# Expert gate and up products with the weights stationary, transposed rows taken ahead of the down product, and a loop without tests

**Trace summary.** How to read it: one execution, slowest core, us unless ns; L and a number is a source line. 1 busy time by engine, 2 the same in 40 slices (tenths; PEclk the granted TensorE clock), 3 DMA queues, 4 the chain that set the end, 5 groups by cost and what they waited for, 6 DMA issues and landing times. The chain is left out here.

```text
span 2845.0 us, 32921 instructions
## 1 busy us (share of the span) xinstructions
PE 2515.7 (88%) x12051; PEld 1571.1 (55%) x12051; DVE 784.1 (28%) x1523; ACT 493.2 (17%) x1315; POOL 485.7 (17%) x574
## 2 busy tenths in 40 slices
PE   6999998999779999869816999979779999999996
PEld 4446655888566676647514666634334444444443
DVE  2016442555355655424420000001221111111110
ACT  1101111333024444423200000001100000000000
POOL 1035121343130000100030000011102112211221
PEclk8999999999569999979958999989879999999998
DMA  4010300000220000056255000032258888888894
GB/s 130 30 59 30 127 2 0 1 1 1 63 32 1 1 1 1 13 151 172 68 148 148 30 1 1 0 128 77 107 198 312 313 310 309 318 312 303 310 318 127
DMA packets 186148, 331.25 MB, mean 116 GB/s; under 512 B 32901, under 2 KB 82318, under 8 KB 185822
## 3 DMA queue, kind: packets, MB, share of 16 engines
q1 hardware_dynamic: 160118, 293.08, 30.4%
q0 software_dynamic: 15472, 28.89, 3.6%
q10 hardware_dynamic: 10432, 7.57, 0.9%
HBM read 307.48 MB, written 51.37 MB: 126 GB/s over the span
## 5 line engine op out<-in xcount | busy, mean ns | idle before, releaser
L2385 PE MATMUL psum<-f_W,f_xT 128*128 128x512 f32 x1024 | 450.6, 598 | 17.0 <-DVE f_xT L2431 16.0
L2385 PEld LDWEIGHTS psum<-f_W,f_xT 128*128 128x128 f32 x1024 | 193.0, 191 | 255.8 <-issue 254.6
L1918 PE MATMUL psum<-hT,x_wg 128*128 128x344 f32 x768 | 227.8, 455 | 20.7 <-DMA x_wg<-w_in 20.7
L419 PE MATMUL psum<-w,hT 128*128 128x512 f32 (+3 forms) x576 | 225.5, 552 | 7.1 <-DMA w<-w_in 7.1
L2395 PE MATMUL psum<-f_W,f_aT 128*128 128x512 f32 x512 | 225.0, 592 | 1.2 <-DVE f_aT L2446 1.2
L1918 PEld LDWEIGHTS psum<-hT,x_wg 128*128 128x128 f32 x768 | 146.8, 191 | 97.5 <-DMA x_wg<-w_in 20.8
L419 PEld LDWEIGHTS psum<-w,hT 128*128 128x128 f32 (+1 forms) x576 | 103.6, 182 | 122.7 <-issue 107.6
L419 PE MATMUL psum<-hT,w 128*128 128x344 f32 x576 | 168.9, 454 | 0.0
L2395 PEld LDWEIGHTS psum<-f_W,f_aT 128*128 128x128 f32 x512 | 97.2, 190 | 123.4 <-issue 123.4
L1491 ACT ACTIVATE a_P<-psum,a_nmax 128x512 f32<-128x512 f32 (+4 forms) x256 | 123.0, 494 | 168.5 <-DVE a_nmax L1420 109.2
L2435 DVE TENSOR_TENSOR f_a<-f_sg,psum 128x512 f32<-128x512 f32 x32 | 22.0, 689 | 460.7 <-ACT f_sg L2416 460.7
(11 more groups left out here) (481 smaller groups left out, 3429.6 us busy)
## 6 DMA issues: line engine op xcount, KB each, us to landing
f_W<-w_gate SPq DMA_DIRECT2D x32, 2048.0 KB, 14.2
f_W<-w_up SPq DMA_DIRECT2D x32, 2048.0 KB, 20.3
f_W<-w_down SPq DMA_DIRECT2D x32, 2048.0 KB, 9.5
k_stage<-cache_nsa SPq DMA_DIRECT2D x128, 192.0 KB, 2.6
w<-w_in SPq DMA_DIRECT2D x6, 2048.0 KB, 7.9
x_wg<-w_in SPq DMA_DIRECT2D x8, 1024.0 KB, 13.7
x<-x_prompt SPq DMA_DIRECT2D x8, 512.0 KB, 4.4
o_x<-x_prompt SPq DMA_DIRECT2D x8, 512.0 KB, 4.3
```

The lines of the kernel that those rows point to most:

```text
L419: ins = nc.tensor.matmul(PS[i % 4][0:m_rows, 0:n], lhsT, rhs, start=(k == 0), stop=(k == KD - 1))
L1918: ins = nc.tensor.matmul(PS[b + i][:, 0:n], wg[q % 3][:, k, i, c:c + P], hT[:, k, t0:t0 + n], start=(k == 0), stop=(k == KD - 1))
L2385: ins = nc.tensor.matmul(PS[bank][:, :], xT[par][:, k, :], w[par][:, k, :], start=(k == 0), stop=(k == KD - 1))
```

**Old kernel.**

- median of 3 runs (2845.04 to 2850.43): 2845.91 us
- profiled execution, its own time: 2846.74 us
- its span in the trace: 2845.0 us
- TensorE busy: 2515.7 us (88%)
- gate and up products (L2385), 1024 matmuls: 450.6 us busy, 17.0 us idle ahead of them
- down products (L2395), 512 matmuls: 225.0 us busy, 1.2 us idle ahead of them
- DMA rate in the expert loop, 2200 to 2800 us: 311 GB/s

**Task.**

```python
def expert_block(args):
    xb, e = args
    return (jax.nn.silu(xb @ w_gate[e]) * (xb @ w_up[e])) @ w_down[e]
...
return jnp.zeros((M, D), h.dtype).at[s_tok].add(out[dest] * s_w[:, None])
```

**Change tried.** The gate and up products now have the 128 x 128 tiles of the weights stationary and the 128 transposed rows moving: for each of the four column groups of `w_gate` and `w_up`, eight matmuls of 128 columns. The result stands in PSUM already transposed, so `a` and its transposes go, and SiLU and product write `aT` directly (two buffers). TensorE transposes the rows of block b+1 right after gate and up of block b, ahead of down of b-1; ScalarE and VectorE copy them out ahead of copying the output. The first 32 blocks run in a loop without tests. The diff is cut by lines that only rename or drop semaphores.

```diff
@@ -43,7 +43,6 @@
 MAXBLK = 48
 MAXOVER = 16
 ROUND = 12582912.0
-MINBLK = 32
 
 
 Q0, KC0, VC0, KS0, VS0, KW0, VW0, NG0 = 0, 512, 640, 768, 896, 1024, 1152, 1280
@@ -2272,15 +2271,15 @@
         counts_opened = sem("counts_opened")
         wg, wu, wd, gu_loaded, d_loaded, load_gate_and_up, load_down = weights
 
-         aT_done, down_done, out_act, out_dve, out_free, scale_ready) = ([sem(n + str(i)) for i in range(2)] for n in (
+         down_done, out_act, out_dve, out_free, scale_ready) = ([sem(n + str(i)) for i in range(2)] for n in (
         T = Region(L, A_HT, A_CONST)
         x = [T(f"f_x{i}", [P, D]) for i in range(2)]
         xT = [T(f"f_xT{i}", [P, KD, P]) for i in range(2)]
-        sg, a = T("f_sg", [P, FE]), T("f_a", [P, FE])
-        aT = T("f_aT", [P, 4, P])
+        sg = T("f_sg", [P, FE])
+        aT = [T(f"f_aT{i}", [P, 4, P]) for i in range(2)]
         out = [T(f"f_out{i}", [P, D]) for i in range(2)]
         scale = [T(f"f_scale{i}", [P, 8]) for i in range(2)]
         gidx, sidx = (L.at(f"f_idx{i}", A_W + 98304 + 416 + 32 * i, [P, 2, 2], I32) for i in range(2))
@@ -2292,19 +2291,35 @@
 
             nothing = lambda *a: None
             first, tail, rest = first or nothing, tail or nothing, rest or nothing
-            n = engine.value_load(blocks[0:1, MAXBLK:MAXBLK + 1], min_val=MINBLK, max_val=MAXBLK)
+            n = engine.value_load(blocks[0:1, MAXBLK:MAXBLK + 1], min_val=NE, max_val=MAXBLK)
             first(0, 1, 1, 0)
             rest(0, 1, 1)
-            with engine.Fori(0, MAXBLK // 2) as i:
-                for par, b, number in ((1, 2 * i + 1, i + 1), (0, 2 * i + 2, i + 2)):
-                    with engine.If(b < n):
-                        first(par, number, i + 2, b)
-                    if tail is not nothing:
-                        with engine.If(b < n + 1):
-                            tail(1 - par, i + 1)
-                    if rest is not nothing:
+
+            def step(b, par, i):
+                first(par, i + 1 if par else i + 2, i + 2, b)
+                tail(1 - par, i + 1)
+                rest(par, i + 1 if par else i + 2, i + 2)
+
+            with engine.Fori(0, NE // 2 - 1) as i:
+                step(2 * i + 1, 1, i)
+                step(2 * i + 2, 0, i)
+            step(NE - 1, 1, NE // 2 - 1)
+            with engine.If(n < NE + 1):
+                tail(1, NE // 2)
+            with engine.If(n > NE):
+                with engine.Fori(NE // 2, MAXBLK // 2) as i:
+                    for par, b, number in ((0, 2 * i, i + 1), (1, 2 * i + 1, i + 1)):
                         with engine.If(b < n):
-                            rest(par, number, i + 2)
+                            first(par, number, i + 1 + par, b)
+                        if tail is not nothing:
+                            with engine.If(b < n + 1):
+                                tail(1 - par, i + par)
+                        if rest is not nothing:
+                            with engine.If(b < n):
+                                rest(par, number, i + 1 + par)
+                if tail is not nothing:
+                    with engine.If(n > MAXBLK - 1):
+                        tail(1, MAXBLK // 2)
             return n
 
         @block.sync
@@ -2317,7 +2332,7 @@
             sp.sem_inc(counts_opened, 1)
 
             def load(par, u, u_next, b):
-                if isinstance(b, int):
+                if isinstance(b, int) and b == 0:
                     return
                 e = sp.value_load(blocks[0:1, bass.ds(b, 1)], min_val=0, max_val=NE - 1)
                 sp.wait_ge(gu_done[par], u)
@@ -2381,29 +2396,24 @@
                 pe.wait_ge(xT_dve[par], u)
                 pe.wait_ge(gu_loaded[par], 32 * u)
                 for w, bank in ((wg, 2), (wu, 3)):
-                    for k in range(KD):
-                        ins = nc.tensor.matmul(PS[bank][:, :], xT[par][:, k, :], w[par][:, k, :], start=(k == 0), stop=(k == KD - 1))
+                    for c in range(4):
+                        for k in range(KD):
+                            ins = nc.tensor.matmul(PS[bank][:, c * P:(c + 1) * P], w[par][:, k, c * P:(c + 1) * P], xT[par][:, k, :], start=(k == 0), stop=(k == KD - 1))
                 ins.then_inc(gu_done[par], 1)
+                transpose_rows(1 - par, u_next)
 
             def down(par, u):
-                pe.wait_ge(aT_done[par], u)
+                pe.wait_ge(a_done[par], u)
                 pe.wait_ge(d_loaded[par], 16 * u)
                 pe.wait_ge(out_act[1 - par], u + par)
                 pe.wait_ge(out_dve[1 - par], u + par)
                 for half in range(2):
                     for k in range(4):
-                        ins = nc.tensor.matmul(PS[5 + half][:, :], aT[:, k, :], wd[par][:, k, 512 * half:512 * half + 512], start=(k == 0), stop=(k == 3))
+                        ins = nc.tensor.matmul(PS[5 + half][:, :], aT[par][:, k, :], wd[par][:, k, 512 * half:512 * half + 512], start=(k == 0), stop=(k == 3))
                 ins.then_inc(down_done[par], 1)
 
-            def transposes(par, u, u_next):
-                transpose_rows(1 - par, u_next)
-                pe.wait_ge(a_done[par], u)
-                for k in range(4):
-                    ins = nc.tensor.transpose(PS[4][:, k * P:(k + 1) * P], a[:, k * P:(k + 1) * P], C["ident"])
-                ins.then_inc(atp_done[par], 1)
-
             transpose_rows(0, 1)
-            each_block(pe, gate_and_up, down, transposes)
+            each_block(pe, gate_and_up, down)
 
         @block.scalar
         def _(act):
@@ -2414,6 +2424,7 @@
             def silu(par, u, u_next, b):
                 act.wait_ge(gu_done[par], u + 1)
                 nc.scalar.activation(sg[:, :], PS[2][:, :], ACT.Silu).then_inc(silu_done[par], 1)
+                copy_rows(1 - par, u_next)
 
             def copy_out(par, u):
                 act.wait_ge(out_free[par], u)
@@ -2422,7 +2433,7 @@
                 nc.scalar.activation(out[par][:, 0:512], PS[5][:, :], ACT.Copy, scale=scale[par][:, 0:1]).then_inc(out_act[par], 1)
 
             copy_rows(0, 1)
-            each_block(act, silu, copy_out, lambda par, u, u_next: copy_rows(1 - par, u_next))
+            each_block(act, silu, copy_out)
 
         @block.vector
         def _(dve):
@@ -2432,7 +2443,8 @@
 
             def times_up(par, u, u_next, b):
                 dve.wait_ge(silu_done[par], u)
-                nc.vector.tensor_tensor(a[:, :], sg[:, :], PS[3][:, :], ALU.mult).then_inc(a_done[par], 1)
+                nc.vector.tensor_tensor(aT[par][:, :, :].rearrange("p k n -> p (k n)"), sg[:, :], PS[3][:, :], ALU.mult).then_inc(a_done[par], 1)
+                copy_rows(1 - par, u_next)
 
             def copy_out(par, u):
                 dve.wait_ge(out_free[par], u)
@@ -2440,13 +2452,8 @@
                 dve.wait_ge(down_done[par], u + 1)
                 nc.vector.tensor_scalar(out[par][:, 512:1024], PS[6][:, :], scale[par][:, 0:1], None, ALU.mult).then_inc(out_dve[par], 1)
 
-            def copies(par, u, u_next):
-                copy_rows(1 - par, u_next)
-                dve.wait_ge(atp_done[par], u)
-                nc.vector.tensor_copy(aT[:, :, :], PS[4][:, :].rearrange("p (k n) -> p k n", k=4)).then_inc(aT_done[par], 1)
-
             copy_rows(0, 1)
-            each_block(dve, times_up, copy_out, copies)
+            each_block(dve, times_up, copy_out)
 
 
 def load_constants(nc, L, table):
```

More of the change, by code:

```diff
@@ L2273, in block_experts @@
         wg, wu, wd, gu_loaded, d_loaded, load_gate_and_up, load_down = weights
-        (x_loaded, stored, gidx_ready, sidx_ready, tp_done, xT_act, xT_dve, gu_done, silu_done, a_done, atp_done,
-         aT_done, down_done, out_act, out_dve, out_free, scale_ready) = ([sem(n + str(i)) for i in range(2)] for n in (
-             "x_loaded", "stored", "gidx", "sidx", "tp", "xT_act", "xT_dve", "gu", "silu", "a", "atp",
-             "aT", "down", "out_act", "out_dve", "out_free", "scale"))
+        (x_loaded, stored, gidx_ready, sidx_ready, tp_done, xT_act, xT_dve, gu_done, silu_done, a_done,
+         down_done, out_act, out_dve, out_free, scale_ready) = ([sem(n + str(i)) for i in range(2)] for n in (
+             "x_loaded", "stored", "gidx", "sidx", "tp", "xT_act", "xT_dve", "gu", "silu", "a",
+             "down", "out_act", "out_dve", "out_free", "scale"))
         T = Region(L, A_HT, A_CONST)
```

**Predicted.** TensorE paces the expert loop and would now wait for gathered rows: the period grows from 22.70 to 28.8 us, 6.1 more, about 183 us over some 30 blocks, giving 3030 us, range 2995 to 3105.

**Outcome.**

| | before | after |
|---|---|---|
| median | 2847.8 us (4 runs) | 3075.49 us (4 runs, 3073.61 to 3077.69) |
| ratio | | 1.08, 95% interval 1.0781 to 1.0819 |
| span of the profiled execution | 2845.0 us | 3076.0 us |
| period of the expert loop, mean of 29 blocks | 22.70 us | 30.66 us |

The period is the time from one transposition of gathered rows to the next. Up to the first of them, the start of the expert stage, the two executions need 2088.9 and 2090.0 us; the stage itself and the end of the kernel take 756.1 and 986.0 us. So 229.9 of the 231.0 us between the spans lie there.

A forecast was written before the change was run, and what follows sets the result against it.

The forecast's parts named there:

- The rows land 21.0 us after a down product: Expert loop: gather issued at +14.0 takes 7.0 us; TensorE wants its rows at +14 to +15.6 and must wait.
- The form costs little: Expert loop, gate and up: 128 half-width products take at most 15.6 us a block against 14.0, hidden in the wait.
- Without the wait the block would fall to 22 or 23 us: Expert loop on TensorE: were nothing else moved, dropping four product transposes and a half-microsecond gap gives about 22 to 23 us.
- Behind the wait stand 0.9 us of transposes and 6.9 us of down product: Expert loop on TensorE: eight transposes and the down product follow the rows' landing; period 28.8 us, 6.1 more.
- the loss was named, up to 3 us: TensorE, idle 6 us in each block, may be granted less clock for a while, adding up to 3 us each.
- the 183 of the sum: Expert loop: about 30 blocks wait for gathered rows, their period 6.1 us longer, 183 us in all.
- The loop without tests gives back tenths of a block on GpSimd: Expert loop on GpSimd: a loop with fewer tests may return some tenths per block.

**Why the prediction was right, and where it fell short.**

The prediction said slower, 3030 us with a range of 2995 to 3105; the kernel took 3075.49. The main cause of the outcome is the one it named: the transposes of the gathered rows were moved ahead of the down product, while GpSimd still gathers those rows only after it has stored the output of an earlier block. With this order alone put into the old kernel it took 3082.1 us in one run; with the order alone taken back in the changed kernel it took 2854.1 us, and with the order kept but the gather issued some 8 us earlier 2838.8 us.

- **The rows land 21.0 us after a down product, and TensorE must wait for them.** Right: in the changed kernel it is 20.87 us on average, over 26 blocks, until the transposes start, and they waited 30 times behind the first block, 6.3 us on average.
- **The form costs little and disappears in the wait.** Right: the 128 small matmuls of a block take 14.4 us (at most 15.6 were predicted) against 13.8 for the 32 wide ones. They are a quarter as wide, 128 columns against 512, and not half, as the prediction calls them; its sum used 128 columns. The Trainium skill, in "TensorE: Matmul & The Clock Gate", section "Architectural detail: the array is 16× 32×32, not 1× 128×128", says that TensorE can pull a weight load ahead of matmuls that are still in flight. The trace agrees: a load lasts 193 ns on average, yet a matmul with its load follows every 14.39 / 128 = 0.112 us.
- **Without the wait the block would fall to 22 or 23 us, as four transposes and a gap go away.** Inside the range, but the reason was wrong for the old order: with the order put back, the block took 23.27 us, against 22.70 before. The transposes of the product had stood in the time in which the rows are copied out of PSUM, and without them that time is a gap of 1.0 us. Only with the rows transposed early and there in time does the gap close: with the gather issued earlier, the blocks that wait for no weights take 22.1 us, and with the waits for weights it is 22.60 on average.
- **Behind the wait stand 0.9 us of transposes and 6.9 us of down product, a period of 28.8 us.** This is the term that was mis-sized. It took the full clock; the loss was named, up to 3 us, and stood in the range but not in the sum. Measured, these two steps take 9.86 us: the clock falls to 1.2 GHz in the wait and comes back 3.1 to 5.6 us into the work. With the wait filled by matmuls they took 7.79 us and the period was 28.75 us, against 28.8 predicted. Over 29 blocks the period of 30.66 us makes (30.66 - 22.70) x 29 = 231 us, of which (28.75 - 22.70) x 29 = 175 us are the order and 55 us the clock. The other terms are small and in part cancel: the order's 175 us are 8 less than the 183 of the sum, the end of the kernel gave back 8, and the first and the last blocks cost 7. So 55 - 8 - 8 + 7 = 46 us, which is the distance from 3030 to 3075 but for a microsecond.
- **The loop without tests gives back tenths of a block on GpSimd.** It did so, 0.2 us: the gather is issued 13.8 us after the down product, not 14.0, on average over 26 blocks. From the landing of the store to the issue of the gather it is 1.44 us in the three kernels that have the new loop and this order on GpSimd, and 1.61 in the two with the old one. Its real gain lies elsewhere and was not foreseen: at the end. From the end of GpSimd's last issue of a store to the end of the span the kernel before takes 2845.0 - 2827.35 = 17.7 us and the changed one 3076.0 - 3066.58 = 9.4 us. The old loop always makes the steps for 48 blocks, and 16 of them are empty here; the old kernel with the order alone changed, which keeps that loop, takes 17.5 us as well, and the changed kernel with the order put back 9.4. Once the last store has landed, GpSimd still has to pass 42 compare-and-branch instructions in the old loop, which takes 9.0 us with the register work between them, and 2 in the new one, 0.9 us; the other engines are through sooner. These 8 us are why the latter is only 7 us slower than before, although its period is 0.57 us longer.

The two rows that show the end, the last store issue of before and of after:

```profile
2825.80 1.55 POOL L2360 DMA_INDIRECT out_y_sample<-f_out,f_idx  x1 [0.30 <-issue]
```

```profile
3065.03 1.55 POOL L2375 DMA_INDIRECT out_y_sample<-f_out,f_idx  x1 [0.31 <-issue]
```

On the clock, the Trainium skill, in "TensorE: Matmul & The Clock Gate", section "HAM oscillation — how this bites in real kernels", describes a matmul kernel whose wait for each tile's data sends the clock down every time, so that each tile starts cold. The trace agrees: 6.2 us of idle time, then a granted clock of 0.50 in the transposes, in the block looked at; in each block behind a full wait the eight transposes took 1.97 us instead of 1.04; and where the wait was filled it stayed at 1.00.

**What to carry to other kernels.**

In a software pipeline, a step moved earlier on one engine moves the deadline of everything that feeds it. Before moving it, follow its operand back to the engine that brings it and look at what that engine waits for first. Here the gather had 1.7 us to spare and was wanted 8.3 us earlier (14.4 instead of 22.7 us after the down product). With its issue moved as well, the kernel took 2838.8 us: the loss of 8% is gone, and of the 8.6 us gained on the kernel before, 6.6 are the shorter end of the loop. The new order and form bring little there, since the weights then set the period (22.60 us against 22.70).

Price a new wait with what stands behind it at the lower clock. An engine that idles for some microseconds in each period does not resume at full speed, and here that was a quarter of the whole loss (55 of 228 us).

When a bundle of changes is timed, its parts can hide each other: the form costs 0.56 us a block where nothing waits, the loop gains 8 us once, and neither can be read from the total, where the wait covers the one and outweighs the other.

**What the runs showed of the hardware that was not expected.**

- TensorE's clock had fallen to 1.2 GHz by the end of a 6.2 us wait, and it was back only 5.2 us after work resumed (3.1 to 5.6 us over the blocks), although the stretch of 14 us ahead of the wait had been busy without a gap. The cost is 2.07 us a block, and useless matmuls in the wait bring it back: 3029 us against 3075.
- Empty passes of a loop with tests are not free at the end of a program: 16 blocks' worth of them, 42 compare-and-branch instructions on GpSimd instead of 2, cost 8.1 us there (9.0 against 0.9 us from the landing of the last store to the end of the tests).
- An f32 matmul of 128 columns with new weights each time follows its neighbour every 0.112 us, one of 512 columns every 13.83 / 32 = 0.432 us: a quarter of the columns for 26% of the time.
